# Causal mask of an attention block: added by VectorE into the scores, in place of a matmul

## The chip, the cores and the metric

One core of a Trainium2 chip runs the whole program. The time is that of the device for one execution, in microseconds (us); less is better. Engines: TensorE (PE in the rows, PEld for its weight loads), VectorE (DVE), ScalarE (ACT), GpSimd (POOL), SyncE (SP), and the DMA queues.

## What is computed

A decoder of two layers over 1024 tokens of width 1024, all in float32. The first layer mixes by a convolution and a causal attention, the second by a gated product in chunks; each is followed by a mixture of 32 experts and a gated embedding. The part that matters here is the attention of the first layer: 8 heads, 96 dimensions for queries and keys, 64 for values, over blocks of 128 queries.

```python
ATTN_BLOCK = 128
def attend(args):
    q_blk, blk = args
    s = jnp.einsum('bqhd,bkhd->bhqk', q_blk, k).astype(jnp.float32) * scale
    q_idx = blk * ATTN_BLOCK + jnp.arange(ATTN_BLOCK)
    s = jnp.where(key_idx[None, :] <= q_idx[:, None], s, NEG_INF)
    pr = jax.nn.softmax(s, axis=-1).astype(v.dtype)
    return jnp.einsum('bhqk,bkhd->bqhd', pr, v)
```

## The kernel before

The program gives each engine its own instruction list, written out by hand, and joins them by semaphores. The attention runs in TURNS = 4 turns of two heads (u = 0, 1) each, and a turn has STEPS = 16 steps n; b = n mod 8 is the block of queries. Three turns are a loop (Fori) whose waits compare with a value worked out from the loop's index; the fourth is written out. Block b has b + 1 blocks of keys, since later keys are masked, so its scores are 128 queries by (b + 1) x 128 keys.

TensorE in step n (`turn` in `att_pe`): the scores of step n + 1 into PSUM (`scores`, L1024, banks 0 and 1 or 2 and 3 in turn), then the mask product (L1027), which adds ident x causal into the last 128 columns; for b below 4, one part of the next head's query or key product (`head_product`, L716, 6 or 4 passes of 512 columns; not in the last head); then it waits for the exponential of step n and transposes the probabilities, up to four blocks of 128 into bank 4 or 5 by turns (L1044, PT_GROUPS); then it multiplies the transposed probabilities of step n - 1 with the values (`weigh`, L1059). A group of transposes waits until the group two before it has been copied out of its bank. The scores of step n + 1 wait for the exponential of step n - 1, which frees their banks.

VectorE in step n (`turn` in `att_dve`): the row maximum of step n + 1 over PSUM, negated (`row_max`, L1113); the copy of the odd groups of transposes to SBUF (`pt_out`, L1076); for b = 2 to 5 one of four operations of the rotary embedding of the next head (`rope_step`, L908 to L914); then for step n - 1 the reciprocal of the row sum (L1119) and the scaling of the output (L1121, `norm_out`). `L` is `dve_chain.link`: the instruction increments a semaphore, and VectorE waits for it before the next one (L77 to L79). In the last head, after steps 9, 11 and 13, VectorE and ScalarE split a weight of the output product into a high and a low part (SPLIT_STEPS; `w_lo`, L417, `w_hi`, L413).

ScalarE in step n: the exponential of step n + 1 with the maximum as bias and the row sum as second output (L1087), the copy of a head product (L723, L724), and the copy of the even groups of transposes (L1099).

`causal` is a 128x128 tile in SBUF with 0 on and below the diagonal and -1e30 above it. `s_sc` counts the finished scores, `s_max` the maxima, `s_exp` the exponentials.

Of the kernel before, what the change touches and what calls it, by code (L numbers as in the profile page):

```python
# [26 lines left out]
ALU = mybir.AluOpType  # L27
# [3 lines left out]
P = 128  # L31
# [69 lines left out]
def program(nc, A, out):  # L101
    with ExitStack() as ctx:
        names = {}

        def sem(name):
            assert name not in names, name
            names[name] = ctx.enter_context(nc.semaphore(name))
            return names[name]
# [12 lines left out]
        def keep(name, shape, dt=F32):  # L121
            t = nc.alloc_sbuf_tensor_at(name, shape, dt, offset=top[0])
            top[0] += (int(np.prod(shape[1:])) * (2 if dt is BF16 else 4) + 31) // 32 * 32
            return t
# [6 lines left out]
        ident = keep("ident", [P, P])  # L131
        ones = keep("ones", [P, P])
        causal = keep("causal", [P, P])
# [34 lines left out]
        def bank(b, n=1):  # L168
            return banks[:, b * 512:(b + n) * 512]
# [14 lines left out]
        dve_chain = Tally(sem("dve_chain"))  # L184
# [429 lines left out]
        s_sc = sem("s_sc")  # L614
# [31 lines left out]
        def place(*group):  # L646
            return GROUPS.index(group)
# [7 lines left out]
        for g, group in enumerate(GROUPS):  # L655
            if group[0] == "in" and group[1] >= 2 and group[2] < 2:
                _, n, b, hf = group
# [54 lines left out]
        def head_product(pe, dst, m, hf, b):  # L712

            rank, nk, first, step, w = ((cq, 3, 0, DQK, DQK), (ckv, 2, WQ, NOPE, NOPE))[m]
            for k in range(nk):
                ins = pe.matmul(dst[0:w, :], wh[:, b, first + k * step:first + k * step + w],  # L716
                                rank[:, k, hf * 512:(hf + 1) * 512], start=(k == 0), stop=(k == nk - 1))
            return ins
# [255 lines left out]
        STEPS = 2 * NT  # L974

        def ahead(eng, *sems):
            for s in sems:
                eng.nop().then_inc(s, 1)
# [11 lines left out]
        def turns(eng, turn):  # L990

            with eng.Fori(0, TURNS - 1) as i:
                turn(i, False)
            turn(TURNS - 1, True)
# [13 lines left out]
        def att_pe(pe):  # L1008
            ahead(pe, s_ptr, s_pv)

            def scores(i, n, last=False):
                u, b = n // NT % 2, n % NT
                if b in (4, 5) and not (last and u == 1):
                    pe.wait_ge(s_qkv, 8 * i + (4 * u + b))
                if n >= 1:
                    pe.wait_ge(s_exp, STEPS * i + (n - 1 + 1))
                if b == 0 and n > 0:
                    pe.wait_ge(s_qkv, 8 * i + (4 * (n // NT) + 1))
                    pe.wait_ge(s_rope, 2 * i + (n // NT + 3))
                for c in range(0, (b + 1) * P, 512):  # L1020
                    w = min(512, (b + 1) * P - c)
                    dst = bank(2 * (n % 2), 2)[:, c:c + w]
                    last = c + w == (b + 1) * P
                    ins = pe.matmul(dst, qk[0:DQK, u, b * P:(b + 1) * P], qk[0:DQK, 2 + u, c:c + w],  # L1024
                                    start=True, stop=not last)

                pe.matmul(dst[:, w - P:w], ident[:], causal[:], start=False, stop=True).then_inc(s_sc, 1)  # L1027

            def turn(i, last):
                for n in range(STEPS):  # L1030
                    u, b = n // NT, n % NT
                    if not (last and n + 1 == STEPS):
                        scores(i, n + 1, last)
                    if b < 4 and not (last and u == 1):
                        if b == 0:
                            pe.wait_ge(s_wh[1 - u], 16 * i + 16 * (1 + u))
                        pe.wait_ge(s_qkv, 8 * i + (4 * u + b + 1))
                        head_product(pe, bank(FILL[b]), b // 2, b % 2, 1 - u).then_inc(s_proj, 1)
                    pe.wait_ge(s_exp, STEPS * i + (n + 2))
                    for nn, j0, cnt, g in PT_GROUPS:  # L1040
                        if nn == n:
                            pe.wait_ge((s_pta, s_ptd)[g % 2], GT // 2 * i + (g // 2 + 1))
                            for j in range(j0, j0 + cnt):
                                ins = pe.transpose(bank(4 + g % 2)[:, (j - j0) * P:(j - j0 + 1) * P],  # L1044
                                                   prob[:, n % 2, j * P:(j + 1) * P], ident[:])
                            ins.then_inc(s_ptr, 1)
                    if n >= 1:
                        weigh(i, n - 1)
                weigh(i, STEPS - 1)

            def weigh(i, n):

                u, b = n // NT, n % NT
                for nn, _, _, g in PT_GROUPS:
                    if nn == n:
                        pe.wait_ge((s_pta, s_ptd)[g % 2], GT // 2 * i + (g // 2 + 2))
                pe.wait_ge(s_o, STEPS * i + max(n, 1))
                for j in range(b + 1):
                    ins = pe.matmul(bank(6 + n % 2)[:, 0:VD], pt[:, n % 2, j * P:(j + 1) * P],  # L1059
                                    vals[j // 4][:, j % 4, bass.ds(2 * VD * i + VD * u, VD)],  # L1060
                                    start=(j == 0), stop=(j == b))
                ins.then_inc(s_pv, 1)

            pe.wait_ge(*reader[place("head", 1, 1)])
            pe.wait_ge(s_rope, 3)
            pe.wait_ge(s_va, NT - len(V_DVE))
            pe.wait_ge(s_vd, len(V_DVE))
            scores(0, 0)
            turns(pe, turn)

        def pt_out(eng, write, parity, s_done, i, n):
            for nn, j0, cnt, g in PT_GROUPS:
                if nn == n and g % 2 == parity:
                    eng.wait_ge(s_ptr, GT * i + (g + 2))
                    eng.wait_ge(s_pv, STEPS * i + (max(n - 1, 0) + 1))
                    write(pt[:, n % 2, j0 * P:(j0 + cnt) * P], bank(4 + g % 2)[:, 0:cnt * P]).then_inc(s_done, 1)  # L1076
# [29 lines left out]
        def att_dve(dve):  # L1106
            ahead(dve, s_ptd, s_o)
            L = dve_chain.link

            def row_max(i, n):  # L1110
                b = n % NT
                dve.wait_ge(s_sc, STEPS * i + (n + 1))
                dve.tensor_reduce(lrow[:, 2 * NT + b:2 * NT + b + 1], bank(2 * (n % 2), 2)[:, 0:(b + 1) * P],  # L1113
                                  axis=AXX, op=ALU.max, negate=True).then_inc(s_max, 1)

            def norm_out(i, n):
                u, b = n // NT, n % NT
                total = lrow[:, u * NT + b:u * NT + b + 1]
                L(dve, dve.reciprocal(total, total))  # L1119
                dve.wait_ge(s_pv, STEPS * i + (n + 2))  # L1120
                dve.tensor_scalar(ytok[:, b, bass.ds(2 * VD * i + VD * u, VD)], bank(6 + n % 2)[:, 0:VD],  # L1121
                                  total, None, ALU.mult).then_inc(s_o, 1)

            def turn(i, last):
                for n in range(STEPS):
                    u, b = n // NT, n % NT
                    if not (last and n + 1 == STEPS):
                        row_max(i, n + 1)
                    pt_out(dve, dve.tensor_copy, 1, s_ptd, i, n)
                    if last and n in SPLIT_STEPS:  # L1130
                        out0.g.w_lo(dve, SPLIT_STEPS.index(n))
                    if 2 <= b < 6 and not (last and u == 1):
                        if b == 2:
                            dve.wait_ge(s_qkv, 8 * i + (4 * u + 3))
                        rope_step(dve, 1 - u, b - 2)
                    if n >= 1:
                        norm_out(i, n - 1)
                norm_out(i, STEPS - 1)

            row_max(0, 0)  # L1140
            with dve.Fori(0, TURNS - 1) as i:
                dve_chain.enter(i, 2 * 3 + STEPS)
                turn(i, False)
            dve_chain.leave(TURNS - 1)
            turn(TURNS - 1, True)
# [1536 lines left out]
```

## Time and profile before

| what | value |
|---|---|
| time of the runs | 2472.24 us median of 3 (2472.06 to 2473.53) |
| time of the profiled execution | 2473.04 us |
| its span, first to last instruction | 2471.3 us |
| granted TensorE clock, mean of the span | 0.969 |
| TensorE busy | 2326.8 us, 94% |
| VectorE busy | 1617.4 us, 65% |
| ScalarE busy | 1326.5 us, 54% |
| attention stage in the span | about 268 to 525 us |

A timeline row gives the start, the time from the start of the first to the end of the last of the merged instructions, the engine and the line; in brackets is the idle time of the engine before it and what ended it. TensorE's passes overlap, so the distance between two starts is what a pass costs, and not its length. A float32 matmul runs as two passes (x2 in the rows).

### The profile page before, as it was taken

The numbers are of one execution on the slowest core, as the hardware profiler recorded it, in microseconds if no ns is written. First come the engines' busy times: TensorE is split into PE (matmuls) and PEld (weight loads), VectorE is DVE, ScalarE is ACT, GpSimd is POOL, SyncE is SP. The second block draws the span as 40 slices with busy tenths as digits, with TensorE's granted clock in tenths as the row PEclk, the third lists the DMA queues.
The fourth block names the chain that finished last, engine by engine and source line by source line (L and its number), as shares of the span: only waits on it lengthen the run. The fifth ranks groups of instructions, "written<-read, shape, count | busy, mean of one in ns | idle before, by whom it ended". The sixth has DMA issues, their size and how long they took to land.

```text
span 2471.3 us, 29646 instructions
## 1 busy us (share of the span) xinstructions
PE 2326.8 (94%) x10800; PEld 1840.2 (74%) x10800; DVE 1617.4 (65%) x1412; ACT 1326.5 (54%) x1347; POOL 339.1 (14%) x281
## 2 busy tenths in 40 slices
PE   6999999989589999999999999997699999999997
PEld 5768566668278888888858887884588888888676
DVE  6162455542678888888865523624788888889664
ACT  4311333322268787878853333312578878787643
POOL 1100000000012121212113101000122222121030
PEclk8999999989789999999999999999799999999999
DMA  4100102000489999999961422104599999999811
GB/s 175 52 21 4 72 7 86 0 1 18 162 301 383 382 387 388 387 387 382 383 255 35 151 97 68 62 1 179 203 389 384 391 385 382 384 384 383 331 52 77
DMA packets 143207, 529.57 MB, mean 214 GB/s; under 512 B 18432, under 2 KB 19712, under 8 KB 138784
## 3 DMA queue, kind: packets, MB, share of 16 engines
q1 hardware_dynamic: 123616, 490.81, 52.6%
q0 software_dynamic: 19520, 37.79, 4.0%
q8 instruction: 47, 0.77, 0.1%
q14 instruction: 24, 0.20, 0.0%
HBM read 515.95 MB, written 46.14 MB: 227 GB/s over the span
## 4 chain that ended last, share of the span: by engine, by line
PE 91%; DVE 5%; ACT 1%; issue 1%; DMA 1%; SPq 0%; DVEq 0%; ACTq 0%; POOLq 0%
PE banks L1596 14%; PE banks L1598 14%; PE banks L1597 14%; PE banks L2258 7%; PE banks L450 5%; PE banks L452 5%; PE banks L451 5%; PE banks L716 3%; PE banks L738 3%; PE banks L740 3%; PE banks L739 3%; PE banks L1024 2%; PE banks L1575 2%; PE banks L1944 2%; PE banks L1059 2%
## 5 line engine op out<-in xcount | busy, mean ns | idle before, releaser
L1562 DVE TENSOR_TENSOR m__lo<-ring,m__hi 128x2048 fp32r<-128x2048 f32 x384 | 862.9, 2288 | 119.5 <-ACT m__hi L1559 119.3
L1559 ACT ACTIVATE m__hi<-ring 128x2048 fp32r<-128x2048 f32 x384 | 721.0, 1911 | 123.5 <-PE banks L1598 84.5
L1596 PE MATMUL banks<-m__hi,m__xh 128*128 128x512 f32 x1024 | 406.8, 397 | 5.0 <-DVE m__xl L1709 4.7
L1598 PE MATMUL banks<-m__hi,m__xl 128*128 128x512 f32 x1024 | 401.2, 392 | 0.0
L1597 PE MATMUL banks<-m__lo,m__xh 128*128 128x512 f32 x1024 | 401.0, 392 | 0.0
L1596 PEld LDWEIGHTS banks<-m__hi,m__xh 128*128 128x128 f32 x1024 | 193.8, 189 | 45.6 <-DVE m__xl L1709 5.5
L1598 PEld LDWEIGHTS banks<-m__hi,m__xl 128*128 128x128 f32 x1024 | 193.3, 189 | 40.7
L1597 PEld LDWEIGHTS banks<-m__lo,m__xh 128*128 128x128 f32 x1024 | 193.8, 189 | 38.5
L1750 POOL DMA_INDIRECT m__xg<-xn_dram,idx_x x64 | 172.4, 2695 | 152.5 <-DVE idx_x L1486 100.4
L1596 PE MATMUL banks<-m__hi,m__hh 128*128 128x512 f32 x496 | 193.1, 389 | 0.0
L1598 PE MATMUL banks<-m__hi,m__hl 128*128 128x512 f32 x496 | 193.0, 389 | 0.0
L1597 PE MATMUL banks<-m__lo,m__hh 128*128 128x512 f32 x496 | 193.0, 389 | 0.0
L1755 POOL DMA_INDIRECT y_dram<-m__y,idx_y x64 | 65.4, 1021 | 879.3 <-ACT m__y L1688 879.3
L738 PE MATMUL banks<-x_hi,ring_lo 128*128 128x512 f32 (+1 forms) x288 | 116.9, 406 | 5.7 <-DVE x_lo L562 5.7
L1087 ACT ACTIVATE mix_yt<-banks,mix_lrow 128x128 f32<-128x128 f32 (+3 forms) x64 | 47.4, 741 | 130.2 <-DVE mix_lrow L1113 130.2
L740 PE MATMUL banks<-x_hi,ring_lo 128*128 128x512 f32 (+1 forms) x288 | 115.8, 402 | 0.0
L739 PE MATMUL banks<-x_lo,ring_lo 128*128 128x512 f32 (+1 forms) x288 | 114.1, 396 | 0.0
L1596 PEld LDWEIGHTS banks<-m__hi,m__hh 128*128 128x128 f32 x496 | 93.1, 188 | 19.3
L1598 PEld LDWEIGHTS banks<-m__hi,m__hl 128*128 128x128 f32 x496 | 93.1, 188 | 19.3
L1597 PEld LDWEIGHTS banks<-m__lo,m__hh 128*128 128x128 f32 x496 | 93.1, 188 | 19.3
L450 PE MATMUL banks<-out_hi,out_xh 128*128 128x512 f32 x256 | 103.1, 403 | 2.6 <-DVE out_xl L427 2.3
L2224 DVE TENSOR_TENSOR ring_lo<-ring,mix_hi 128x2048 fp32r<-128x2048 f32 x16 | 36.7, 2292 | 103.3 <-ACT mix_hi L2220 103.3
(306 smaller groups left out, 3919.3 us busy)
## 6 DMA issues: line engine op xcount, KB each, us to landing
ring<-w_gate SPq DMA_DIRECT2D x128, 1024.0 KB, 10.1
ring<-w_up SPq DMA_DIRECT2D x128, 1024.0 KB, 11.6
ring<-w_down SPq DMA_DIRECT2D x128, 1024.0 KB, 10.1
p_rows<-y_dram SPq DMA_DIRECT2D x16, 1024.0 KB, 5.3
ring<-w_in_o SPq DMA_DIRECT2D x16, 1024.0 KB, 5.1
xn_dram<-m_r_xn SPq DMA_DIRECT2D x16, 512.0 KB, 2.6
ring<-w_ple_gate SPq DMA_DIRECT2D x8, 1024.0 KB, 9.1
ring<-w_in_e SPq DMA_DIRECT2D x10, 768.0 KB, 4.4
```

The source lines that it names most:

```text
L450: pe.matmul(bank(4 + c), x_hi, w_hi, start=(k == 0), stop=False)
L451: pe.matmul(bank(4 + c), x_hi, w_lo, start=False, stop=False)
L738: pe.matmul(out, w_hi, x_hi, start=(half == 0 and k == 0), stop=False)
L739: pe.matmul(out, w_hi, x_lo, start=False, stop=False)
L740: ins = pe.matmul(out, w_lo, x_hi, start=False, stop=(half == 1 and k == 3))
L1559: eng.activation(self.hi[:, slot, :], src, ACT.Copy).then_inc(self.s_hi.sem, 1)
L1562: eng.tensor_tensor(self.lo[:, slot, :], src, self.hi[:, slot, :].bitcast(F32), ALU.subtract)\
L1596: pe.matmul(o, xhk, wh_, start=st, stop=False)
L1597: pe.matmul(o, xhk, wl_, start=False, stop=False)
L1598: ins = pe.matmul(o, xlk, wh_, start=False, stop=en)
L1750: return pool.indirect_dma_start(rows, None, xn_dram, bass.IndirectOffsetOnAxis(ap=idx, axis=0), bounds_check=T - 1, oob_is_err=False)
L2258: ins = pe.matmul(bank(self.SETS[panel] + j), stay, move, start=(k == 0 and m == 0), stop=(k == KD - 1 and m == 2))
```

## The change

The scores' last matmul closes the accumulation itself and signals `s_sc`. The mask product is gone. `row_max` gets an addition of `causal` onto the last 128 columns of the scores, in place in PSUM, linked to the row maximum by `dve_chain`; the number of links per turn is raised by 16.

```diff
--- before.py
+++ after.py
@@ -1020,11 +1020,9 @@
                 for c in range(0, (b + 1) * P, 512):
                     w = min(512, (b + 1) * P - c)
                     dst = bank(2 * (n % 2), 2)[:, c:c + w]
-                    last = c + w == (b + 1) * P
                     ins = pe.matmul(dst, qk[0:DQK, u, b * P:(b + 1) * P], qk[0:DQK, 2 + u, c:c + w],
-                                    start=True, stop=not last)
-
-                pe.matmul(dst[:, w - P:w], ident[:], causal[:], start=False, stop=True).then_inc(s_sc, 1)
+                                    start=True, stop=True)
+                ins.then_inc(s_sc, 1)
 
             def turn(i, last):
                 for n in range(STEPS):
@@ -1110,6 +1108,8 @@
             def row_max(i, n):
                 b = n % NT
                 dve.wait_ge(s_sc, STEPS * i + (n + 1))
+                own = bank(2 * (n % 2), 2)[:, b * P:(b + 1) * P]
+                L(dve, dve.tensor_tensor(own, own, causal[:], ALU.add))
                 dve.tensor_reduce(lrow[:, 2 * NT + b:2 * NT + b + 1], bank(2 * (n % 2), 2)[:, 0:(b + 1) * P],
                                   axis=AXX, op=ALU.max, negate=True).then_inc(s_max, 1)
 
@@ -1139,7 +1139,7 @@
 
             row_max(0, 0)
             with dve.Fori(0, TURNS - 1) as i:
-                dve_chain.enter(i, 2 * 3 + STEPS)
+                dve_chain.enter(i, 2 * 3 + 2 * STEPS)
                 turn(i, False)
             dve_chain.leave(TURNS - 1)
             turn(TURNS - 1, True)
```

## Rows read from the trace of the kernel before

**Rows 1.** Chain of waits, 268 to 512 us; table by windows (after POOL: granted clock).

```profile
by line: PE banks L716 25.4%; PE banks L1024 25.1%; PE banks L1059 19.0%; PE banks L1044 11.5%; issue 5.7%; PE banks L1027 5.1%; DVE mix_lrow L1113 4.5%; ACT mix_xt L1099 1.6%; ACT out_hi L413 1.5%; ACT mix_yt L1087 1.0%; ACTq L1084 0.1%; A
...
268.00:484.00 216.00, 212.47 (x1138) 142.66 (x1139) 116.24 (x239) 79.17 (x179) 0.00 (x0) 1.00 0.07 28
```

**Rows 2.** Timeline, TensorE at mask products: start us, us, engine, line.

```profile
327.47 1.09 PE L1044 MATMUL banks<-ident,mix_yt 128*128 128x128 f32 x8 [0.57 <-ACT mix_xt L1099]
...
332.18 0.39 PE L1027 MATMUL banks<-causal,ident 128*128 128x128 f32 x2
...
332.40 2.74 PE L716 MATMUL banks<-mix_cq,mix_wh 128*96 128x512 f32 x6
...
339.83 0.39 PE L1027 MATMUL banks<-causal,ident 128*128 128x128 f32 x2
...
340.15 1.93 PE L716 MATMUL banks<-mix_ckv,mix_wh 128*64 128x512 f32 x4
```

**Rows 3.** Timeline of the later half of one head: start us, us, engine, line.

```profile
346.12 0.66 PE L1044 MATMUL banks<-ident,mix_yt 128*128 128x128 f32 x4
...
346.81 0.69 DVE L1076 COPY mix_xt<-banks 128x512 f32<-128x512 f32 x1 [1.62 <-PE banks L1044]
...
347.55 1.31 DVE L910 STREAM_SHUFFLE mix_rt<-mix_qk 32x1024 f32<-32x1024 f32 x1
...
348.89 0.16 DVE L1119 RECIPROCAL mix_lrow<-mix_lrow 128x1 f32<-128x1 f32 x1
349.21 0.28 DVE L1121 TENSOR_SCALAR mix_xt<-banks,mix_lrow 128x64 f32 x1 [0.15 <-DVE mix_lrow L1119]
...
349.41 0.95 DVE L1113 TENSOR_REDUCE mix_lrow<-banks 128x1 f32<-128x768 f32 x1
...
350.58 1.22 DVE L912 TENSOR_TENSOR mix_rt<-mix_rt,mix_trig 32x1024 f32<-32x1024 f32 x1
...
351.36 0.59 ACT L1099 ACTIVATE mix_xt<-banks 128x512 f32<-128x512 f32 x1
...
351.74 0.39 PE L1027 MATMUL banks<-causal,ident 128*128 128x128 f32 x2
351.83 0.17 DVE L1119 RECIPROCAL mix_lrow<-mix_lrow 128x1 f32<-128x1 f32 x1
...
352.00 0.88 PE L1044 MATMUL banks<-ident,mix_yt 128*128 128x128 f32 x6
...
352.35 1.08 DVE L1113 TENSOR_REDUCE mix_lrow<-banks 128x1 f32<-128x896 f32 x1
...
355.35 0.28 DVE L1121 TENSOR_SCALAR mix_xt<-banks,mix_lrow 128x64 f32 x1
355.55 0.39 PE L1027 MATMUL banks<-causal,ident 128*128 128x128 f32 x2
...
355.97 1.23 DVE L1113 TENSOR_REDUCE mix_lrow<-banks 128x1 f32<-128x1024 f32 x1 [0.34 <-PE banks L1027]
...
358.41 0.59 ACT L1099 ACTIVATE mix_xt<-banks 128x512 f32<-128x512 f32 x1
...
359.05 1.09 PE L1044 MATMUL banks<-ident,mix_yt 128*128 128x128 f32 x8 [0.57 <-ACT mix_xt L1099]
```

**Rows 4.** Groups by line and shape, VectorE: shape xcount | busy us, mean ns | idle before.

```profile
L1113 DVE TENSOR_REDUCE mix_lrow<-banks 128x1 f32<-128x128 f32 x8 | 2.3, 292 | 1.2 <-PE banks L1027 0.9
...
L1445 DVE TENSOR_TENSOR m_r_tmp<-m_r_oh,banks 128x256 f32<-128x256 f32 x4 | 1.5, 418 | 0.1
...
L1450 DVE TENSOR_TENSOR m_r_over<-m_r_small,m_r_iot 128x112 f32<-128x112 f32 x2 | 0.5, 274 | 0.1
```

**Rows 5.** Table by windows and timeline, last head; columns as in groups 1 and 3.

```profile
498.60:503.80 5.20, 5.17 (x16) 3.96 (x17) 3.14 (x3) 3.00 (x4) 0.00 (x0) 0.50 0.00 0
...
498.63 1.11 PE L1044 MATMUL banks<-ident,mix_yt 128*128 128x128 f32 x4 [3.62 <-ACT mix_yt L1087]
...
517.58 1.74 PE L1044 MATMUL banks<-ident,mix_yt 128*128 128x128 f32 x8 [4.50 <-ACT mix_xt L1099]
```

## Prediction

> **What bounds the kernel now.** I read the chain of waits first, cut to the attention stage (268 to 512 us), since the edit touches nothing else [rows 1]. The reader is to see that TensorE holds most of it: head products (L716), scores (L1024), probabilities times values (L1059), transposes (L1044), and the mask product L1027 with 5.1%. VectorE's row maximum L1113 has 4.5%. The table by windows says the same: TensorE busy 212.47 of 216 us from 268 to 484. So a matmul taken from this stage looks like time won. But a busy share tells nothing of which wait ends last, and TensorE has two waits per head that come back at the same place. So I then laid the timeline of one head side by side for the three engines [rows 3]; the forecast comes from there.
>
> One head is eight blocks of 128 queries, b = 0 to 7. The transposes of b = 7 start at 327.47 and again at 359.05 [rows 2, 3]: 31.58 us a head, and 8 heads.
>
> **What is removed.** 64 mask products of two matmul passes each. A row's 0.39 us is the length of overlapping passes; the price is the distance from its start to that of the next work: 332.18 to 332.40, 0.22 us [rows 2]. In front of the narrower head products of b = 3 and 4 the distance is 0.32 us (339.83 to 340.15) [rows 2]; I take 0.22 there too, because the transposes behind those products are also 0.1 late, so I put the 0.1 down to the change of shape, which stays. The other bound, 0.32 saved at those two places, is 0.2 us a head more. If TensorE were never waiting, 8 x 0.22 = 1.76 us a head and 64 x 0.22 = 14 us in all would be won.
>
> **What is added.** 64 additions on VectorE, 128x128 float32, PSUM plus SBUF into PSUM, each followed by a wait on its own semaphore before the row maximum starts. No row of before writes PSUM from VectorE. Nearest from below: an addition of 112 columns in SBUF, 274 ns; from above: a product of 256 columns that reads PSUM, 418 ns; the row maximum over exactly 128 columns of PSUM takes 292 ns [rows 4]. I take 0.29 us. The Trainium skill (VectorE: DVE Perf Modes, "The TRN2 errata") has (N+151)/0.96 ns for a float32 tensor_tensor, 291 ns at N = 128; the sum would be the same.
>
> The wait: VectorE's independent neighbours overlap. The scaling at 349.21 lasts 284 ns and the maximum starts at 349.41, 0.08 before its end [rows 3]. Linked neighbours don't: the linked product at 350.58 ends at 351.80 and the reciprocal starts at 351.83, a gap of 0.03 [rows 3]. In the loop, the short linked reciprocal (348.89 + 0.16) is followed only at 349.21, a gap of 0.15 [rows 3]; that one also computes an address, so I take 0.03 and keep 0.15 as a bound. One step of VectorE thus grows by x = 0.29 + 0.03 = 0.32 us.
>
> Here a rule speaks otherwise. The trace has an overlap of 0.08 without a wait and a gap of 0.03 with one. The Trainium skill (VectorE: DVE Perf Modes, "The DRAIN you can't avoid") says that the next operation waits for the pipeline in either case and that the semaphore costs nothing extra; by that, x would be 0.29 - 0.08 = 0.21 at most, which is the faster rival below.
>
> **Where this lies in a head.** Take the time from the transposes of b = 3 (346.12) [rows 3].
>
> First stretch, to the transposes of b = 5 at 352.00, 5.88 us. Two routes end there. TensorE's own: two mask products lie on it, and L1027 at 351.74 plus 0.22 is 351.96. The other: PSUM copy 346.81, shuffle 347.55, reciprocal 348.89, scaling 349.21, maximum of b = 5 at 349.41, its exponential, ScalarE's copy 351.36 to 351.95, on which these transposes wait for their bank. They are equal within 0.05 us, by chance. VectorE has no idle time from 346.81 on, so the added step lengthens the second route to 5.88 + 0.32 = 6.20, and the two products saved on the first only make TensorE wait for it. Result +0.32, not -0.44.
>
> Second stretch, to the transposes of b = 7 at 359.05. VectorE runs on without idle time: maximum 349.41, copy, product 350.58, reciprocal 351.83, scaling, maximum of b = 6 at 352.35, and is free for the next at 355.35 + 0.28 - 0.08 = 355.55; that maximum starts at 355.97, when TensorE's scores are in. So 0.42 of slack. After: two additions (b = 5 and 6) put VectorE 0.64 later, free at 356.19. TensorE comes to the end of the scores of b = 7 at 352.32 + 3.55 = 355.87 (352.00 to 355.55 is 3.55), and from the end of a product's stream to VectorE's start the rows have 0.42 - 0.22 = 0.20, so 356.07: VectorE is the later one. The third addition starts at 356.19 and the maximum at 356.51, 0.54 later than before: 3 x 0.32 less the slack of 0.42. Behind that maximum hang the exponential, ScalarE's copy 358.41 to 359.00 and then the transposes of b = 7, for which TensorE already waits 0.57 us [rows 3]; they come 0.54 late. TensorE's wait there grows to about 1.3 us.
>
> Third stretch, from there to the next transposes of b = 3 (18.65 us): TensorE works through with head products as cover, and the four mask products of b = 1 to 4 are won in full: 4 x 0.22 = 0.88. The additions of these blocks lie beside head products of 1.9 to 2.7 us and cost nothing; without those products each would cost as in the second stretch, as in the last head. The product of b = 0 lies before the wait at b = 7 and wins nothing.
>
> Per head: 3x - 0.42 - 0.88 = 3x - 1.30, with x = 0.32 a gain of 0.34 us. Seven heads: 2.4 us.
>
> **The last head** has no head products, but three weight splits on ScalarE and VectorE. TensorE waits 3.62 us at 498.63 and 4.50 us at 517.58 for a chain of split, scaling, maximum, exponential [rows 5]. Following it: the mask product of b = 1 saves 0.22, that of b = 2 turns into +0.09 (the addition may start some 0.2 earlier than the maximum did and takes 0.32); then +0.32 for b = 3 and one more before the second split. From there TensorE's waits take over from VectorE's: the maximum of b = 6 is back to about -0.14, and the last addition gives +0.32. End of stage +0.2 us for x = 0.32, moving about 3 us per us of x.
>
> Sum: 24x - 9.9, which is -2.2 us at x = 0.32. Everything behind the attention shifts by that: the output product waits for the last head, and the transfers of the experts follow the buffers that TensorE and VectorE release. Nothing is moved on SyncE's or GpSimd's queue. The profiled execution took 2473.04 us (span 2471.3, 1.7 around it), so it would give 2470.8; it lay 0.8 above the median 2472.24 of the runs, and against the median I get 2470.0 us, a gain of 0.09%.
>
> About 0.2% (4.9 us) is what a measurement here can tell from no change.
>
> **The rivals.**
> 1. *VectorE's step is cheaper, faster.* x = 0.20: 24 x 0.20 - 9.9 = -5.1, and with 0.32 saved at b = 3 and 4 another 1.4, 2465.7 to 2467.1. For it: all linked rows are of other shapes, and PSUM as target may be cheap. Against it: 0.29 stands between two near rows, and gaps of 0.03 stand behind each linked row. It counts as faster from x = 0.21. The skill's rule above is this case. Chance 0.20.
> 2. *VectorE becomes the clock of the stage, slower.* Place: the queue from b = 5 to b = 7, three additions in a row. Price: up to 0.418 + 0.15 = 0.57 a step, 24 x 0.57 - 9.9 = +3.8, 2476.0. It decides from x = 0.41, and passes 0.2% only at x = 0.62. For it: writing PSUM from VectorE is in no row, and a short linked operation in the loop shows 0.15. Against it: that gap holds an address computation too. Chance 0.13, of which 0.05 beyond 0.2%.
> 3. *TensorE's clock falls in the loop, slower.* The granted clock is 1.00 from 268 to 484 us, with waits of 0.57 per head [rows 1, 3], and 0.50 from 498.6 to 503.8 behind the wait of 3.62 [rows 5]. TensorE's wait at b = 7 becomes 1.3, and a new one of 0.8 comes at b = 5. If they sufficed, some 5 us per head at 1.2 GHz in place of 2.4 would cost 2.6 each, 18 us in all: 2488. Nothing between 0.57 and 3.6 is in the rows; 1.3 is nearer to the harmless one. Chance 0.04.
> 4. *All 14 us are won*: 2458. It needs VectorE's route to hold slack at b = 5 and b = 7, against [rows 3]. Chance 0.02. That the change doesn't do what it says is excluded: the addition stands in the one function that forms every row maximum.
>
> **How the numbers follow.** Forecast case (x from 0.22 to 0.40, a gain of 0 to 4.6 us): 0.61. Predicted 2470.0. The range goes from rival 1 to the upper bound of rival 2, with a microsecond for shifts of the clock's return behind the last head's waits: 2465 to 2477. Faster by over 0.2%: 0.20 + 0.02 = 0.22. Slower by over 0.2%: 0.05 + 0.04 = 0.09. Same: 0.61 and the rest of rival 2, 0.69.
>
> **What would show it.** The addition's own row near 290 ns, its maximum 0.03 behind it. The period of a head, from one set of eight transposes to the next, 31.24 for 31.58. TensorE's idle time before L1044 from 0.04 to some 0.8 at b = 5 and from 0.57 to about 1.3 at b = 7, released by ScalarE. VectorE's maximum of b = 7 no longer waiting for TensorE. The clock at 1.00 in the loop. I am wrong if the additions run well under 0.25 or over 0.40 us, if the wait at b = 5 doesn't appear, or if the granted clock falls inside the loop.

## The result and the profile after

| kernel | median us | range | runs |
|---|---|---|---|
| before | 2472.15 | 2471.82 to 2474.76 | 6 |
| changed | 2482.21 | 2479.03 to 2483.83 | 6 |

The ratio is 1.0037, with a 95% interval of 1.0024 to 1.0050: slower by 0.37%, some 10 us, where 2470.0 was forecast. The profiled execution of the changed kernel took 2483.8 us; its page begins:

```profile
span 2482.0 us, 29502 instructions
## 1 busy us (share of the span) xinstructions
PE 2326.0 (94%) x10672; PEld 1831.3 (74%) x10672; DVE 1634.7 (66%) x1476; ACT 1324.6 (53%) x1347; POOL 340.1 (14%) x281
```

TensorE's busy time is 2326.0 us for 2326.8 before, though 128 passes are gone; the span is 10.7 us longer. So taking the passes out brought no time back: the matmuls that are left take longer.

Where the 10.7 us lie is seen from the transposes of b = 7, eight at a time, which mark each head. This is TensorE's timeline of the changed kernel at the seven heads with head products (line numbers have moved: L1042 is the transposes, L1097 ScalarE's copy, L1085 the exponential, L1112 the addition):

```profile
296.33 1.90 PE L1042 MATMUL banks<-ident,mix_yt 128*128 128x128 f32 x8 [1.60 <-ACT mix_xt L1097]
...
329.22 1.09 PE L1042 MATMUL banks<-ident,mix_yt 128*128 128x128 f32 x8 [1.22 <-ACT mix_xt L1097]
...
360.76 1.50 PE L1042 MATMUL banks<-ident,mix_yt 128*128 128x128 f32 x8 [1.35 <-ACT mix_xt L1097]
...
395.32 1.90 PE L1042 MATMUL banks<-ident,mix_yt 128*128 128x128 f32 x8 [1.22 <-ACT mix_xt L1097]
...
428.49 1.09 PE L1042 MATMUL banks<-ident,mix_yt 128*128 128x128 f32 x8 [1.35 <-ACT mix_xt L1097]
...
459.74 0.44 PE L1042 MATMUL banks<-ident,mix_yt 128*128 128x128 f32 x2 [1.23 <-ACT mix_xt L1097]
...
495.86 1.06 PE L1042 MATMUL banks<-ident,mix_yt 128*128 128x128 f32 x8 [1.14 <-ACT mix_xt L1097]
```

The last of the seven rows in the kernel before:

```profile
485.30 1.06 PE L1044 MATMUL banks<-ident,mix_yt 128*128 128x128 f32 x8 [0.58 <-ACT mix_xt L1099]
```

Before, these waits were 0.57 or 0.58 and a head took 31.57 us on average. Now the waits are 1.14 to 1.35 (1.60 in the first), and the last row stands at 495.86, 10.56 later. From there to the end of the span little has changed: the last head takes 32.71 us for 32.28, and the rest is equal within 0.3. Nearly the whole loss is in the seven heads.

The distances between the rows don't agree with each other: 32.89, 31.54, 34.56, 33.17, 31.25, 36.12. The table by windows (the number after POOL is the granted clock) shows what sets them apart:

```profile
296.40:299.50 3.10, 3.10 (x16) 3.10 (x16) 0.76 (x2) 0.83 (x3) 0.00 (x0) 0.51 0.00 0
361.30:367.90 6.60, 6.60 (x25) 5.21 (x23) 1.84 (x6) 1.16 (x3) 0.00 (x0) 0.50 0.00 0
395.50:398.50 3.00, 3.00 (x16) 3.00 (x15) 0.76 (x2) 0.71 (x3) 0.00 (x0) 0.50 0.00 0
460.40:470.50 10.10, 10.10 (x39) 8.48 (x38) 2.12 (x7) 1.16 (x3) 0.00 (x0) 0.50 0.00 0
268.00:484.00 216.00, 203.74 (x967) 128.80 (x968) 121.86 (x277) 74.18 (x172) 0.00 (x0) 0.94 0.08 28
```

Behind four of the seven waits TensorE's clock stands at 0.50, its level of 1.2 GHz, for some 3.4, 6.8, 3.4 and 10.2 us, and over 268 to 484 us it is 0.94 where it was 1.00 [rows 1]. The eight transposes at 395.32 take 1.90 us, those at 428.49 take 1.09. 23.8 us at half the clock are 11.9 us of lost TensorE time. To be explained are 11.2: the two heads without a fall take 31.25 and 31.54 us for a forecast of 31.24, and six heads at their mean of 31.39 would have been 188.3 us where they took 199.5.

The steps within a head, from one head of the changed kernel (this is the timeline of the same stretch as [rows 3]; the row at 360.76 ends in a stretch of low clock):

```profile
347.16 0.66 PE L1042 MATMUL banks<-ident,mix_yt 128*128 128x128 f32 x4
...
350.43 0.29 DVE L1112 TENSOR_TENSOR banks<-banks,causal 128x128 f32<-128x128 f32 x1
350.75 0.96 DVE L1113 TENSOR_REDUCE mix_lrow<-banks 128x1 f32<-128x768 f32 x1
...
353.35 0.88 PE L1042 MATMUL banks<-ident,mix_yt 128*128 128x128 f32 x6 [0.63 <-ACT mix_xt L1097]
...
356.72 0.16 DVE L1119 RECIPROCAL mix_lrow<-mix_lrow 128x1 f32<-128x1 f32 x1
...
357.15 0.28 DVE L1121 TENSOR_SCALAR mix_xt<-banks,mix_lrow 128x64 f32 x1 [0.27 <-DVE mix_lrow L1119]
357.35 0.29 DVE L1112 TENSOR_TENSOR banks<-banks,causal 128x128 f32<-128x128 f32 x1
...
357.68 1.22 DVE L1113 TENSOR_REDUCE mix_lrow<-banks 128x1 f32<-128x1024 f32 x1
...
360.76 1.50 PE L1042 MATMUL banks<-ident,mix_yt 128*128 128x128 f32 x8 [1.35 <-ACT mix_xt L1097]
```

From the transposes of b = 3 (347.16) to those of b = 5 (353.35) it is 6.19 us, forecast 6.20, before 5.88. The addition (350.43) is followed 0.03 us after its end by the maximum. VectorE runs through to the third addition at 357.35 without waiting for TensorE; the transposes of b = 5 wait 0.63 us (0.8 forecast) and those of b = 7 wait 1.35 (1.3 forecast). The addition by itself, all 64 (shortest, median and longest in ns):

```profile
L1112 DVE TENSOR_TENSOR banks<-banks,causal x64: 285/298/300, 269.0 to 525.2; 128x128 f32<-128x128 f32 x64
```

298 ns, forecast 290. The Trainium skill's formula for a float32 addition of two tensors (VectorE: DVE Perf Modes, "The TRN2 errata") gives an estimate of 291 ns, and the rows, 285 to 300, agree.

### The profile page after: what moved, and what is told of

Same layout as the page of the kernel before. It is cut to its first block, busy times and chain, and to the rows that moved or that the text cites. A ratio compares the mean times of both kernels' runs of the same rounds, so it can differ in the third digit from the quotient of the medians.

```text
span 2482.0 us, 29502 instructions
## 1 busy us (share of the span) xinstructions
PE 2326.0 (94%) x10672; PEld 1831.3 (74%) x10672; DVE 1634.7 (66%) x1476; ACT 1324.6 (53%) x1347; POOL 340.1 (14%) x281
## 4 chain that ended last, share of the span: by engine, by line
PE 89%; DVE 6%; issue 2%; ACT 1%; DMA 1%; DVEq 0%; SPq 0%; ACTq 0%; POOLq 0%
PE banks L1596 14%; PE banks L1598 14%; PE banks L1597 14%; PE banks L2258 7%; PE banks L450 5%; PE banks L452 5%; PE banks L451 5%; PE banks L716 3%; PE banks L738 3%; PE banks L740 3%; PE banks L739 3%; PE banks L1575 2%; PE banks L1944 2%; PE banks L1057 2%; PE banks L1023 1%
## 5 line engine op out<-in xcount | busy, mean ns | idle before, releaser
L1085 ACT ACTIVATE mix_yt<-banks,mix_lrow 128x128 f32<-128x128 f32 (+3 forms) x64 | 47.4, 740 | 146.7 <-DVE mix_lrow L1113 146.7
```

## The experiments

Two theories. The *clock theory*: TensorE's wait at b = 7, doubled by VectorE's queue, lets the clock fall, and the low stretches are the loss. The *queue theory*: VectorE's longer queue costs it by itself, and the low clock is a by-product without weight. Each kernel ran beside the kernel before on the same chip; "before" below is the median there, 2472.3 to 2473.2 us. All diffs are against the kernel named, and leave out the line that counts the links of VectorE's chain.

### Filling the wait of the changed kernel (e1)

```diff
+                    if b == NT - 1 and not (last and u == 1):
+                        pe.wait_ge(s_o, STEPS * i + (n - 1))
+                        pe.matmul(bank(6)[:, 0:512], ident[:], cq[:, 0, 0:512], start=True, stop=True)
                     pe.wait_ge(s_exp, STEPS * i + (n + 2))
```

> The changed kernel with one matmul more per head on TensorE (identity by a 128x512 tile, about 0.85 us, result into a PSUM bank that is overwritten next and never read), put just ahead of the wait for the transposes of b = 7, in seven heads. It fits inside the wait of 1.2 to 1.35 us. Clock theory (TensorE's clock falls because of these waits, and the low stretches of some 3.4, 6.8, 3.3 and 10 us in the loop are the loss): granted clock 1.00 from 268 to 484 us, the wait at b = 7 down to 0.4 to 0.5, and 2470 us (2468 to 2472), although TensorE does 6 us more. Queue theory (VectorE's longer queue alone costs the 10 us): nothing moves, 2482 us or more. If 2482 stays with the clock at 1.00, neither holds.

Measured: 2472.62 us, ratio to before 0.9997 (0.9987 to 1.0006). TensorE does 6 us more work and the kernel is 9.6 us faster than the changed one; the median lies 0.6 above the range that the clock theory was given. Its timeline of TensorE (L1045 are the transposes of b = 7):

```profile
295.23 1.09 PE L1045 MATMUL banks<-ident,mix_yt 128*128 128x128 f32 x8 [0.74 <-ACT mix_xt L1100]
...
326.48 1.09 PE L1045 MATMUL banks<-ident,mix_yt 128*128 128x128 f32 x8 [0.37 <-ACT mix_xt L1100]
...
358.01 1.09 PE L1045 MATMUL banks<-ident,mix_yt 128*128 128x128 f32 x8 [0.49 <-ACT mix_xt L1100]
```

and its row by windows:

```profile
268.00:484.00 216.00, 208.66 (x1048) 128.29 (x1047) 132.30 (x298) 79.44 (x184) 0.00 (x0) 1.00 0.07 28
```

The clock is 1.00 in the loop, what is left of the waits is 0.28 to 0.74, and the heads shown take 31.25 and 31.53. The queue theory falls: the same additions in the same places cost nothing without the fall of the clock. That the kernel is no faster than before, although its heads are shorter, lies in the last head: it takes 35.20 us in this execution for 32.28 before, with 13.7 and 20.5 us at the low clock for 6.8 and 17.1.

### Making VectorE late in the kernel before (e2, e3, e15)

The reverse: none of the change, only the wait. Diff of e3 against the kernel before; e2 has 128 and e15 has 1024 in place of 512:

```diff
+                if b == NT - 1 and not (isinstance(i, int) and i == TURNS - 1 and n >= NT):
+                    for w in (512,):
+                        L(dve, dve.tensor_reduce(lrow[:, 2 * NT + b:2 * NT + b + 1], bank(2 * (n % 2), 2)[:, 0:w],
+                                                 axis=AXX, op=ALU.max, negate=True))
                 dve.tensor_reduce(lrow[:, 2 * NT + b:2 * NT + b + 1], bank(2 * (n % 2), 2)[:, 0:(b + 1) * P],
```

> The kernel before, mask product and all, with VectorE's row maximum of b = 7 made later by one linked maximum over 128 columns (0.29 + 0.03 = 0.32 us) in seven heads. TensorE's wait at b = 7 goes from 0.57 to about 0.89. Both theories: 7 x 0.32 = 2.2 us, 2474.4, if the clock holds at that length of wait; clock theory leaves open whether it does, and each fall would add some 2 to 5 us.

Measured: 2475.92 us, 1.0010 (1.0001 to 1.0020), 3.2 us more than its before. Waits are 0.89 to 0.91, heads 31.84 to 31.89, so 0.31 more each or 2.2 in all, and the clock in the loop is as before. The other 1.0 us is not in the loop; the last head took 35.17 us in this execution, with 13.7 us at the low clock behind its first wait.

```profile
268.00:484.00 216.00, 210.64 (x1125) 140.92 (x1124) 116.66 (x244) 78.35 (x178) 0.00 (x0) 1.00 0.08 28
```

> As the run with 0.32 us, but with a linked maximum over 512 columns (0.69 + 0.03 = 0.72 us): TensorE's wait at b = 7 goes from 0.57 to about 1.29, as long as in the changed kernel, with nothing else of the change. Clock theory: the granted clock falls to 0.5 behind several of the seven waits, 7 x 0.72 = 5.0 us plus some 8 to 14 us, 2485 to 2491. Queue theory: 5.0 us alone, 2477.2, clock 1.00.

Measured: 2482.12 us, 1.0043 (1.0029 to 1.0058), 9.4 us more than before, of which 5.0 is the delay itself. TensorE's timeline at four transposes of b = 7:

```profile
296.48 1.09 PE L1044 MATMUL banks<-ident,mix_yt 128*128 128x128 f32 x8 [1.30 <-ACT mix_xt L1099]
...
328.79 1.96 PE L1044 MATMUL banks<-ident,mix_yt 128*128 128x128 f32 x8 [1.29 <-ACT mix_xt L1099]
...
362.71 1.78 PE L1044 MATMUL banks<-ident,mix_yt 128*128 128x128 f32 x8 [1.30 <-ACT mix_xt L1099]
...
398.30 1.09 PE L1044 MATMUL banks<-ident,mix_yt 128*128 128x128 f32 x8 [1.29 <-ACT mix_xt L1099]
```

and its row by windows:

```profile
268.00:484.00 216.00, 208.23 (x1076) 139.62 (x1077) 111.70 (x230) 75.37 (x172) 0.00 (x0) 0.98 0.07 28
```

Every wait is 1.29 to 1.31, and the distances are 32.31, 33.92 and 35.59: the clock fell behind 328.79 (3.4 us) and behind 362.71 (6.8 us), and not behind the other five. So the wait alone lets the clock fall, with mask products and the order of work as before. The time meets neither forecast: 2482.12 lies 4.9 above the queue theory's 2477.2 and 2.9 below the clock theory's 2485 to 2491, since two of seven waits paid, 10.2 us at half the clock or 5.1 us. That it equals the changed kernel's 2482.21 is chance: there some 12 us of the clock's stand against a gain, here 5 of the clock's beside 5 of delay. Five runs lie between 2478.15 and 2488.64, a wide spread for this program.

> The kernel before with VectorE's maximum of b = 7 late by one linked maximum over 1024 columns (1.23 + 0.03 = 1.26 us) in seven heads, so that TensorE's wait is 0.57 + 1.26 = 1.83 us. Clock theory: falls behind at least as many waits as with 1.29 (2 of 7 in that profile), more of them if length decides: 7 x 1.26 = 8.8 us plus 8 to 20, 2490 to 2502. Queue theory: 2481.6, clock 1.00.

Measured: 2505.30 us, 1.0134 (1.0119 to 1.0150), 33 us more than before, for a delay of 8.8. Two rows of its timeline:

```profile
333.20 1.09 PE L1044 MATMUL banks<-ident,mix_yt 128*128 128x128 f32 x8 [1.83 <-ACT mix_xt L1099]
...
366.01 1.57 PE L1044 MATMUL banks<-ident,mix_yt 128*128 128x128 f32 x8 [1.83 <-ACT mix_xt L1099]
```

and its row by windows:

```profile
268.00:484.00 216.00, 205.04 (x1019) 140.44 (x1020) 108.59 (x218) 70.06 (x160) 0.00 (x0) 0.92 0.07 28
```

The clock fell behind five of the seven waits, for up to 13.7 us each, and I had put that too low: the whole is 3 us above the range that the clock theory was given. The 24 us beyond the delay are 3.5 for each wait of 1.83; wait and loss together are some three times the wait's own length.

### Half the filling (e13) and filling at b = 5 (e9)

e13 is e1 with 256 columns in place of 512. e9 has the 256 columns at b = 5 and nothing at b = 7:

```diff
+                    if b == 5 and not (last and u == 1):
+                        pe.wait_ge(s_o, STEPS * i + (n - 1))
+                        pe.matmul(bank(6)[:, 0:256], ident[:], cq[:, 0, 0:256], start=True, stop=True)
```

> The changed kernel with half the filling at b = 7: one matmul of 256 columns (0.43 us) in seven heads, which leaves a wait of 0.8 to 0.95 us. If the length of that wait decides (0.90 kept the clock in the kernel before with VectorE late by 0.32): granted clock 1.00 in the loop and the time of the fully filled kernel, 2472.6 (2470 to 2475). If it is the idle time of b = 5 and b = 7 together, some falls stay: 2475 to 2480.

Measured: 2473.35 us, 1.0003 (0.9994 to 1.0012). Waits at b = 7 are 0.70 to 0.92 (1.17 in the first head), at b = 5 0.63 as in the changed kernel, and there is no fall in the loop:

```profile
268.00:484.00 216.00, 205.43 (x1042) 128.00 (x1042) 132.64 (x299) 78.91 (x182) 0.00 (x0) 1.00 0.07 28
```

> The changed kernel with the additional matmul (256 columns, about 0.43 us) ahead of the wait at b = 5 in seven heads, and none at b = 7: the 0.63 wait at b = 5 goes to 0.2, the 1.2 to 1.35 wait at b = 7 stays. Single-wait theory (the length of the wait at b = 7 alone lets the clock fall): low stretches in the loop as in the changed kernel, 2482. Both-waits theory (the idle time at b = 5 and at b = 7 together does it; with the copy first, where b = 5 waited 0.2 and b = 7 1.2 to 1.36, the profiled execution kept 1.00): the clock holds in most executions, 2470 to 2474. Queue theory has no part in it: periods of a head where the clock holds 31.2 to 31.5.

Measured: 2482.73 us, 1.0041 (1.0027 to 1.0055). The wait at b = 5 is 0.20, that at b = 7 unchanged at 1.14 to 1.35 (1.60 in the first head), and the clock falls behind two of the seven (10.2 and 6.8 us):

```profile
268.00:484.00 216.00, 206.80 (x999) 129.69 (x1000) 125.22 (x283) 75.00 (x174) 0.00 (x0) 0.96 0.08 28
```

So it is the wait at b = 7 that matters; shortening the one at b = 5 bought nothing that shows.

### The change in parts (e4, e8, e16)

The mask goes to VectorE for some blocks only; the others keep the product, in the last head all. Diff against the changed kernel, with the set (1, 2, 3, 4) for e4, (5, 6, 7) for e8:

```diff
+        def by_dve(i, n):
+            return n % NT in (1, 2, 3, 4) and not (isinstance(i, int) and i == TURNS - 1 and n >= NT)
...
-                                    start=True, stop=True)
+                                    start=True, stop=by_dve(i, n) or not final)
+                if not by_dve(i, n):
+                    ins = pe.matmul(dst[:, w - P:w], ident[:], causal[:], start=False, stop=True)
                 ins.then_inc(s_sc, 1)
...
+                for _ in range(by_dve(i, n)):
-                L(dve, dve.tensor_tensor(own, own, causal[:], ALU.add))
+                    L(dve, dve.tensor_tensor(own, own, causal[:], ALU.add))
```

> The change for blocks b = 1 to 4 alone, in the seven heads that have head products; b = 0, 5, 6, 7 and the last head keep the mask product. Both theories: the additions lie beside head products, four mask products of 0.22 us are saved per head, 7 x 0.88 = 6.2 us, 2466.0 (2465 to 2468); wait at b = 7 as before at 0.57, clock 1.00. If the additions cost something beside the head products too, it is 2470 or more.

Measured: 2468.12 us, 0.9982 (0.9973 to 0.9991), 4.6 us less than before and 0.1 above its range. Heads take 30.67 and 30.83, so 0.83 us less each than 31.58, 0.88 forecast; waits at b = 7 are 0.57. Over seven heads that is 5.8 us; in the profiled execution the last head gave 2 of them back (34.3 us for 32.3), with 10.2 us at the low clock behind its first wait for 6.8.

> The complement: additions for b = 5, 6 and 7 alone, in seven heads; the other masks stay products. By the prediction's own steps the transposes of b = 7 come 3 x 0.32 - 0.42 = 0.54 us later in each head and nothing is saved: 7 x 0.54 = 3.8 us, 2476.5 if the clock holds. TensorE's wait at b = 7 is then about 1.1 us, and at b = 5 0.6: clock theory lets it fall behind some of them, 2478 to 2490; queue theory gives 2476.5 with the clock at 1.00.

Measured: 2478.56 us, 1.0017 (1.0008 to 1.0025), 5.3 us more than before. Two rows of its timeline, transposes of b = 7:

```profile
328.62 1.09 PE L1048 MATMUL banks<-ident,mix_yt 128*128 128x128 f32 x8 [1.01 <-ACT mix_xt L1103]
...
360.77 1.09 PE L1048 MATMUL banks<-ident,mix_yt 128*128 128x128 f32 x8 [1.00 <-ACT mix_xt L1103]
```

and its row by windows:

```profile
268.00:484.00 216.00, 205.58 (x1074) 133.22 (x1075) 117.78 (x254) 77.30 (x176) 0.00 (x0) 1.00 0.08 28
```

32.12 to 32.15 us a head, 0.55 more than before where 3 x 0.32 - 0.42 = 0.54 was forecast. The wait is 1.00 and the clock doesn't fall: the queue's part alone, without the clock's. Seven heads make 3.9 of the 5.3 us. The last head took 35.17 us in this execution for 32.28, with 13.7 us at the low clock behind its first wait, which is enough for the rest.

> The kernel with additions for b = 1 to 4 only, each addition made twice (the mask added a second time changes nothing of the result), so VectorE works 4 x 0.32 = 1.3 us more per head beside the head products. By the prediction's third stretch it costs nothing: 2468.1 as with one addition (2467 to 2469.5). If each counted in full it would be 9 us more, 2477; if only that of b = 4 does, ahead of the stretch without idle time, 2.2 us more, 2470.4.

Measured: 2469.86 us, 0.9987 (0.9978 to 0.9996), 2.5 us less than its before, where one addition gave 4.6. The median is 0.4 above the range for additions that cost nothing. Heads take 31.02 and 31.18, 0.35 more than with one. Rows of e4 (exponential of b = 3, transposes of b = 2, scores of b = 4, head product of b = 3):

```profile
339.54 0.69 ACT L1091 ACTIVATE mix_yt<-banks,mix_lrow 128x512 f32<-128x512 f32 x1 [1.85 <-DVE mix_lrow L1120]
...
340.15 0.55 PE L1048 MATMUL banks<-ident,mix_yt 128*128 128x128 f32 x3
...
340.93 1.32 PE L1027 MATMUL banks<-mix_qk 96*128 96x512 f32 x4
...
342.18 1.93 PE L716 MATMUL banks<-mix_ckv,mix_wh 128*64 128x512 f32 x4
```

and of e16, with ScalarE's copy of the head product (L724) and TensorE's weight load for the scores:

```profile
340.52 0.69 ACT L1091 ACTIVATE mix_yt<-banks,mix_lrow 128x512 f32<-128x512 f32 x1 [2.18 <-DVE mix_lrow L1120]
...
340.80 0.55 PE L1048 MATMUL banks<-ident,mix_yt 128*128 128x128 f32 x3
...
341.20 0.58 ACT L724 ACTIVATE mix_qk<-banks 64x512 f32<-64x512 f32 x1
...
341.83 0.30 PEld L1027 LDWEIGHTS banks<-mix_qk 96*128 96x128 f32 x2 [0.22 <-ACT mix_qk L724]
...
343.11 1.93 PE L716 MATMUL banks<-mix_ckv,mix_wh 128*64 128x512 f32 x4
```

From the transposes to the next head product it is 2.03 us and then 2.31, and the difference arises ahead of the scores of b = 4: they start 0.78 us behind the transposes with one addition and 1.03 with two. The exponential of b = 3 comes 0.33 later against the transposes, and behind it on ScalarE stands the copy of the head product, 341.20 to 341.78. The scores of b = 4 wait for it (the wait for `s_qkv` inside `scores`), as five blocks of keys reach into bank 1, where that head product lies. So the second addition of b = 3 costs, and not only that of b = 4, on which the forecast of 2470.4 rested; that this number nearly fits is chance. The cover has an end that the prediction didn't name: one addition per block fits under it, two don't.

### Another order on ScalarE (e5, e6, e7, e14)

For b = 4, 5 and 6 the copy of the transposes goes ahead of the next exponential, so that the transposes of b = 5 and 7 wait for the exponential alone:

```diff
+                    if 4 <= b < 7:
+                        pt_out(act, lambda o, x: act.activation(o, x, ACT.Copy), 0, s_pta, i, n)
                     if not (last and n + 1 == STEPS):
                         exps(i, n + 1)
...
-                    pt_out(act, lambda o, x: act.activation(o, x, ACT.Copy), 0, s_pta, i, n)
+                    if not 4 <= b < 7:
+                        pt_out(act, lambda o, x: act.activation(o, x, ACT.Copy), 0, s_pta, i, n)
```

> The changed kernel with ScalarE's copy of the even group of transposes put ahead of the next exponential in the steps of b = 4, 5 and 6, so that the transposes of b = 5 and b = 7 no longer wait for a copy that stands behind an exponential. Arithmetic of the kernel is the same. By the rows: transposes of b = 5 wait some 0.2 to 0.3 us and not 0.63, those of b = 7 0.7 to 0.9 and not 1.2 to 1.35. Clock theory: 0.9 us was harmless in the run with VectorE late by 0.32, so the clock holds at 1.00 in the loop, period of a head some 30.8 us, 2467 (2465 to 2470). Queue theory: the loss stays, 2478 or more.

Measured, on the changed kernel: 2469.62 us, 0.9992 (0.9983 to 1.0001). Heads take 30.82 and 31.12, nearly the forecast, and the wait at b = 5 is 0.21. But the wait at b = 7 was to be 0.7 to 0.9 and is as long as ever (1.61 in the first head), since the head ahead of it got shorter as well. Two rows of its timeline:

```profile
326.19 1.09 PE L1042 MATMUL banks<-ident,mix_yt 128*128 128x128 f32 x8 [1.23 <-ACT mix_yt L1085]
...
357.30 1.09 PE L1042 MATMUL banks<-ident,mix_yt 128*128 128x128 f32 x8 [1.36 <-ACT mix_yt L1085]
```

and its row by windows:

```profile
268.00:484.00 216.00, 205.72 (x1058) 129.79 (x1058) 133.58 (x302) 82.97 (x184) 0.00 (x0) 1.00 0.08 28
```

Here the same waits left the clock alone in the execution that was profiled. The twelve runs stand at levels: nine from 2467.96 to 2470.67, with mean clocks of 0.967 to 0.971, and three from 2476.84 to 2477.26, all with 0.965.

> The changed kernel with ScalarE's copy first at b = 4 to 6, and the matmul of 512 columns ahead of the wait at b = 7, which falls from 1.24 to 1.36 to about 0.4 to 0.5. If the upper level of the copy-first kernel (2477 in 3 of 12 runs) is the clock behind that wait, it disappears: all runs from 2467 to 2471, median 2469. If it is something else, about a quarter of the runs stay at 2477.

Measured: 2468.75 us, 0.9987 (0.9978 to 0.9996). With the wait filled to 0.37 to 0.50 (0.74 in the first head) all eleven runs lie from 2467.04 to 2470.92. The upper level is gone, which fits a fall of the clock behind the wait in those three runs. It is not shown: no run at the upper level was profiled, and with three in twelve, eleven runs without one can still be chance.

> The kernel before with the same order on ScalarE, mask products kept. The wait at b = 7 goes from 0.57 to about 0.1, 0.5 us per head, 7 x 0.5 = 3.5 us: 2469 (2467.5 to 2471). No theory is told apart by it; it gives the part of the next run that is not the change.

Measured, on the kernel before: 2466.60 us, 0.9976 (0.9967 to 0.9985), 6.6 us less, 0.9 below its range. Heads take 31.08, 0.49 less each as forecast (3.4 us over seven); the last head takes 30.25 us for 32.28, which I had left out. Part of that is the clock: 3.4 us at the low level behind the first wait of the last head for 6.8, and in e3, with 3.4 as well, the last head took 31.30 in the old order.

> Additions for b = 1 to 4 only, and the order on ScalarE: 7 x (0.88 + 0.5) = 9.7 us less than before, 2463 (2461 to 2466), period of a head about 30.2, wait at b = 7 about 0.1, clock 1.00. A version that may beat both kernels.

Measured: 2462.21 us, 0.9953 (0.9940 to 0.9966), 11.0 us less than before and 20 less than the changed kernel. Two rows, transposes of b = 7:

```profile
324.74 1.09 PE L1048 MATMUL banks<-ident,mix_yt 128*128 128x128 f32 x8 [0.16 <-ACT mix_yt L1091]
...
355.10 1.09 PE L1048 MATMUL banks<-ident,mix_yt 128*128 128x128 f32 x8 [0.16 <-ACT mix_yt L1091]
```

Heads of 30.19 and 30.36 us with a wait of 0.16. This beats both kernels with no filling.

### The last head filled as well (e10, e11, e12)

```diff
+                    if last and n in (11, 15):
+                        for _ in range(4 if n == 11 else 4):
+                            pe.matmul(bank(3 if n == 11 else 0), ident[0:DQK, :], qk[0:DQK, 3, 0:512], start=True, stop=True)
                     pe.wait_ge(s_exp, STEPS * i + (n + 2))
```

e10 is e1 with this, e11 the kernel before with this, e12 is e7 with this.

> The changed kernel with its long waits filled everywhere: the additional matmul at b = 7 in seven heads, and in the last head four matmuls of 512 columns (3.4 us) ahead of the transposes of b = 3 and of b = 7, into PSUM banks that nothing reads. Granted clock 1.00 throughout the attention. Against the kernel before with the same matmuls in the last head, this is the change without the clock: 2.2 us less by the prediction's sum, some 2462 (2459 to 2466).

> The kernel before with the four matmuls ahead of each of the two long waits of the last head (3.6 and 4.5 us). The low stretches behind them (6.8 and 17.1 us in the profile of before) should go; some 19 us of TensorE's work in them runs twice as fast, of which half or more is on the chain: 2464 (2461 to 2468). If the clock were no matter, it stays at 2472.

> Additions for b = 1 to 4 only, ScalarE's copy first at b = 4 to 6, and the last head's waits filled: 2462 less some 8 us, 2454 (2451 to 2458), faster than both kernels.

Measured: e10 2467.65 us, 0.9981 (0.9972 to 0.9990); e11 2468.82 us, 0.9987 (0.9978 to 0.9996); e12 2458.47 us, 0.9939 (0.9926 to 0.9953). The filling worked less well than expected: the three lie 1.7, 0.8 and 0.5 us above their ranges. It removed the low stretch of 17.1 us behind b = 7 of the last head, but the wait of b = 3 moved on: in e10 the transposes of b = 5 now wait 3.31 us at 505.57, and the clock is low for 10.2 us around that. In e11 they wait 2.21 at 506.11 with no fall, and 6.8 us at the low clock come later, from 522.4; e12 has twice 3.4. Of the comparison they were made for: the change without falls in the loop is 1.2 us faster than before (2467.65 to 2468.82), within their spread, and with unequal low stretches in the last head. In the loop alone, the last of the seven rows stands at 483.14 in e10 and at 484.56 in e11, 1.4 us earlier.

## Why the prediction was wrong

*The step that failed is rival 3, in its chance and in what it was compared with.* The prediction had the mechanism, its place and the condition: the granted clock of 1.00 with waits of 0.57, 0.50 behind a wait of 3.62, TensorE's wait at b = 7 growing to about 1.3 us, "nothing between 0.57 and 3.6 is in the rows; 1.3 is nearer to the harmless one", chance 0.04. The wait came out at 1.14 to 1.35, and 1.60 in the first head, and the clock fell behind four of seven (1.60, 1.35, 1.22 and 1.23). By distance 1.3 was nearer to 0.57; but no row said that distance counts in this way, and with no row in between, 0.04 rested on nothing and an even chance was as much as could be said. The range (to 2477) left the case out. The price was 18 us if every head paid 2.6; four of seven paid, 12 us by the low stretches, and filling the waits gave back 9.6.

*A share of TensorE's busy time is not its progress.* The sum prices what the change moves. What the longer idle time does to the work behind it has no term there; it stands in rival 3 alone.

Point by point:
- Removed: 0.22 us a product. Right. In e4 four of them give 0.83 us a head for 0.88.
- Added: 0.29 + 0.03. Right: 0.298 and 0.03. The rule of the Trainium skill (VectorE: DVE Perf Modes, "The DRAIN you can't avoid"), by which the semaphore costs nothing extra, doesn't agree with these rows: linked neighbours have a gap of 0.03 and independent ones overlap by 0.08, so the link costs 0.11. Rival 1, which that rule would have made true, did not happen, and neither did rival 4.
- First stretch: +0.32 forecast, +0.31 measured (6.19 for 5.88). TensorE's wait at its end is 0.63, 0.8 forecast.
- Both stretches together, to b = 7: 0.54 forecast. In e8, where nothing is won elsewhere, a head is 0.55 longer. In the head shown above it is 0.67 (347.16 to 360.76, 13.60 for 12.93).
- Third stretch: -0.88 forecast. The heads of e4 give -0.91 and -0.75 in turn, and those of the changed kernel 31.25 and 31.54 for 31.24. Every second head is 0.3 longer than the sum. Of this 0.12 is a gap of 0.27 us between the reciprocal (356.72) and the scaling (357.15) that was 0.15 [rows 3]. The other 0.16 is also in e4, in every second head, and I didn't trace it.
- Queue sum without the clock: -2.2 us forecast. e10 against e11 gives -1.2, in the loop alone -1.4; heads of 31.39 on average for 31.57 are -1.3 over seven, where -2.4 was forecast for the loop. Direction right, about half the size.
- Last head: +0.2 forecast, 32.71 for 32.28, +0.43.
- Rival 2 (VectorE becomes the clock of the stage): didn't happen. It does bound the head from b = 5 to b = 7, as forecast, at the price forecast.
- "Additions beside head products cost nothing": right for one, wrong as a rule (e16).

What stays open: which of the waits above 1.2 us the clock falls behind. The profiled executions with waits of 1.0 to 1.6 us at seven heads had falls behind four (changed kernel), two (e3), two (e9) and none (e5). The shortest wait with a fall was 1.22. Waits of 0.70 to 1.17 had none in e2, e8 and e13; 1.83 had five of seven; 2.21 had none in e11. The waits are equal to 0.02 us in e3 and still two of seven differ, so the length alone doesn't tell which.

## What to carry to other kernels

When a change takes work off TensorE but leaves or lengthens a wait, price the wait twice: its length, and what TensorE's clock does behind it; here additions that by themselves saved 1.2 us made the kernel 10 us slower by way of it. Take the mask (or any such step) off TensorE only in the steps where the engine that gets it has slack and nobody waits for it, which here were the four steps beside head products; put it to the queue of the step, not to its busy share. And where an engine's order puts a copy that frees a bank behind a long operation, turn them round first: that gave 6.6 us here, where the best part of the change gave 4.6 (e4).

## What the runs showed that I had not expected

- Useless work made a kernel faster: one matmul of 0.85 us in each of seven waits, 9.6 us less.
- Behind nearly equal waits the clock's low stretch lasted 3.4, 6.8 or 10.2 us and, behind 1.83 us in e15, up to 13.7. What one fall costs is set by that length more than by the wait.
- The kernel before has the same loss in its last head. Its waits of 3.62 and 4.50 us end at 498.63 and 517.58 [rows 5], and the clock is low for 6.8 and 17.1 us (columns as above, the granted clock behind POOL):

```profile
497.30:504.10 6.80, 5.47 (x18) 4.26 (x19) 4.67 (x8) 3.80 (x6) 0.00 (x0) 0.50 0.00 0
517.80:534.90 17.10, 14.85 (x59) 13.29 (x58) 6.05 (x8) 5.59 (x6) 0.00 (x0) 0.50 0.00 1
```

Where this head was not filled, the first stretch was 3.4 to 13.7 us long, and with mask products and the old order the last head took 31.30 us with 3.4 (e3), 32.28 with 6.8 (before), 34.30 with 10.2 (e4) and 35.17 with 13.7 (e2, e8). Much of the spread between runs of one kernel (2468.1 to 2475.9 for the kernel before on one chip) may be that; it was not measured apart.
- A shorter head doesn't shorten a wait that its own VectorE queue sets: with the copy first, heads lost 0.42 us each and the wait at b = 7 stayed at 1.23 to 1.36 in five of the seven.
